# Experts sorted by row count on the chip: 18 keep a block of 128 rows, 14 share blocks in pairs, each in one half of the array's columns

## The chip, the cores and the metric

The kernel runs on one core of a Trainium2 chip. The metric is the device time of one execution in microseconds (us), as the median of several. All arrays are fp32. The engines are TensorE (PE, its weight loads PEld), VectorE (DVE), ScalarE (ACT), GpSimd (POOL), and SyncE (SP), which here only issues transfers.

## What is computed

The reference runs a mixing block (windowed attention, a linear recurrence, a delta-rule recurrence), puts 16 meta tokens ahead of the 1024 tokens, and then runs two layers. Each layer is a mixer followed by a mixture of experts over rows of 1024 numbers. The change is in the mixture of experts:

```python
p_g = softmax(xf @ wr_g + br_g); g_sel = argmax(p_g)            # 1 of 4 groups
logit_e = (xf @ wr_e + br_e).reshape(n_tok, 4, 8)               # 8 experts in a group
top_v, top_i = lax.top_k(sel, 2)                                # 2 experts for each row
counts = jnp.bincount(eid, length=32)                           # rows of each expert
...
def expert_block(args):                                         # D = 1024, hidden 256
    e, xb = args
    return (silu(xb @ w_gate[e]) * (xb @ w_up[e])) @ w_down[e]
...
out = jnp.zeros((n_tok + 1, D_)).at[row_tok].add(y * row_w[:, None])
```

Layer 0 has 1040 rows (2080 assignments to 32 experts), layer 1 has 1024 rows (2048 assignments). With the inputs used here the experts of layer 0 have between 32 and 107 rows and those of layer 1 between 29 and 111. Sorted by count, the 19th expert has 56 rows in layer 0 and 53 in layer 1, and no expert after it has more.

## The kernel before, in words

Five programs are written out by hand, one for each engine, and meet at semaphores. There is no scheduler: each engine runs its own list in order. For each of the two layers the lists hold the same stages.

**Route and table.** `pe_route` and its partners compute the router's logits. `dve_table` then finds the two experts of each row, counts the rows of each expert (`y.cnt`, with a matmul by ones), gives each assignment a slot (`dest` = block times 128 plus row), and builds `idx`, the list of source rows of each block, with 16 or 18 small matmuls by one-hot matrices (`row1`, `blk1`). Expert e owns block e, and what exceeds 128 rows goes to overflow blocks that run under a branch (`*_over`); none runs with these inputs.

**Experts.** The loop runs over 32 blocks of 128 rows. I call one pass of it an iteration. In iteration b TensorE first waits for the weights of block b (`y.m_we[b]`), then multiplies the rows with the gate and up weights (`pe_gate_up`, 8 matmuls of 128x512), transposes the hidden rows of block b-1 (`pe_hidden`), transposes the input rows of block b+1 (`pe_rows`, 8 transposes, which wait for their gather), and multiplies block b-1 with the down weights (`pe_down`, 4 matmuls of 128x512). So the weights of a block are in use until the end of the next iteration.

**Transfers of this stage.** The weights of one expert are 3,145,728 bytes. There are four weight buffers. SP's list is one queue: after the end of `pe_down` of block b it stores the output of block b (`sp_store`, 0.5 MB) and then loads the weights that go into the freed buffer:

```python
def sp_weights(e, y, b):                                         # L2052
    if b >= 4:
        e.wait_ge(*y.ex.full(("y", b - 4, 1)))
    e.dma_start(y.w[b % 4], io["w_exp"][y.n * NE + b]).then_inc(d_we[b % 4].sem, 16)
...
for b in range(NE):                                              # L2346, in sp_experts
    sp_store(e, y, b)
    if b + 4 < NE:
        sp_weights(e, y, b + 4)
```

The first three loads are issued as soon as routing has ended, before the table is made. The fourth waits for the gathers of blocks 0 and 1, whose buffers stand where it writes. GpSimd gathers the rows of each block with an indirect transfer on a queue of its own (`pool_experts`, three buffers). In layer 0, SP also loads the weights of the next stage inside the loop (`sp_latent_ahead`: `w_c` and `rope` at block 8, 3.2 MB together, and more in the last three blocks). After the experts GpSimd gathers the two outputs of each row and VectorE adds them (`*_combine`).

Of the kernel before, what the change touches and what calls it, by code (L numbers as in the profile page):

```python
# [14 lines left out]
P = 128  # L15
# [26 lines left out]
NBLK = NE + NOV  # L42
# [128 lines left out]
def build(nc, io):  # L171
    ctx = ExitStack()
    with ctx:
# [50 lines left out]
        m_fill = [d_fill.nth() for _ in range(NE, NBLK)][-1]  # L224
# [413 lines left out]
        def sp_first(e):  # L638
            e.dma_start(chan, io["chan"]).then_inc(d_chan.sem, 16)
            for i in range(NT):  # L640
                if i == NT // 2:
                    e.dma_start(w_view["q"], io["w_in_q"]).then_inc(d_win[0].sem, 16)
                e.dma_start(x_bufs[i], io["x"][P * i:P * (i + 1), :]).then_inc(d_row[i].sem, 16)
            e.dma_start(w_view["kv"], io["w_in_kv"]).then_inc(d_win[1].sem, 16)
            e.wait_ge(*pj.full(last_of["q"]))
            e.dma_start(w_view["ga"], io["w_in_ga"]).then_inc(d_win[0].sem, 16)
            e.wait_ge(*m_zero)
            for b in range(NE, NBLK):
# [899 lines left out]
        counts = take(32)  # L1548
        rstd = take(NS)
# [58 lines left out]
        def plan_layer(layer):  # L1608
# [15 lines left out]
            y.base_e, y.valid, y.upper = take(NE), take(y.ns), take(P)  # L1624
# [35 lines left out]
            y.ovx, y.ovs = take(NOV, NE), take(NOV)  # L1660
            y.rowi, y.blki, y.rowf, y.blkf = (take(y.ns, 2) for _ in range(4))
# [5 lines left out]
            if layer == 0:  # L1667
                y.to_exp, y.exp, y.before_in, y.hot, y.m_cnt = (signal("table_" + n) for n in
                                                               ("to_exp", "exp", "before", "hot", "counts"))
            else:  # L1670
                y.to_exp, y.exp, y.hot = layers[0].to_exp.after(2), layers[0].exp.after(2), layers[0].hot.after(2 * NS)
                y.before_in, y.m_cnt = layers[0].before_in.after(1), layers[0].m_cnt.after(1)
# [11 lines left out]
            y.m_xe = [d_xe[b % 3].nth() for b in range(NE)]  # L1684
            y.m_y = [d_y[b % 3].nth() for b in range(NE)]
            order = [(("x", 0, 0), "V"), (("x", 0, 1), "S")]
            for b in range(NE):
                order.append((("gu", b), "V"))
                if b:
                    order.append((("ht", b - 1), "S"))  # L1690
                if b + 1 < NE:
# [3 lines left out]
            order += [(("ht", NE - 1), "S"), (("y", NE - 1, 0), "V"), (("y", NE - 1, 1), "S")]  # L1695
            y.ex = Banks(banks, *y.rb.rest(), order)
            y.gated = layers[0].gated.after(NE) if layer else signal("expert_gate")
# [125 lines left out]
        def dve_ids(e, y):  # L1823
            e.wait_ge(*y.ids_g.at(1))
            for t, n in ((y.io32, NE), (y.io4, NG), (y.io128, P), (y.io48, NBLK)):
                e.tensor_copy(t, y.ci.bitcast(I32)[:, 0:n]).then_inc(*V.up())
            e.wait_ge(*y.ids_g.at(2))
            e.tensor_copy(y.tokf, y.tokid.bitcast(I32)).then_inc(*V.up())
            e.wait_ge(*V.last())
            e.tensor_tensor(y.tokf, y.tokf, y.valid, ALU.mult).then_inc(*V.up())  # L1830
            e.tensor_scalar(y.full, y.io32, float(P), float(P), ALU.mult, ALU.add).then_inc(*V.up())
            e.tensor_scalar(y.base_e, y.io32, float(P), None, ALU.mult).then_inc(*y.ids.up())
# [78 lines left out]
        def dve_table(e, y):  # L1911
# [65 lines left out]
            e.wait_ge(*y.tb.empty("count"))  # L1977
            n_more = (L - 1) // P
# [25 lines left out]

            e.tensor_tensor(y.ovx[0:1], bc_last(y.io48[0:1, 0:NOV], NE), bc_mid(y.cum[0:1], NOV), ALU.is_ge).then_inc(*V.up())
            after()
            e.tensor_reduce(y.ovs[0:1], y.ovx[0:1], AX.X, ALU.add).then_inc(*V.up())
            after()
            e.tensor_scalar(y.ovs[0:1], y.ovs[0:1], float(NE - 1), None, ALU.min).then_inc(*V.up())
            after()  # L2010
            e.tensor_copy(counts.bitcast(I32)[0:1, 1:1 + NOV], y.ovs[0:1]).then_inc(*V.up())
            e.tensor_copy(counts.bitcast(I32)[0:1, 0:1], y.cum[0:1, NE - 1:NE]).then_inc(*y.m_cnt.up())
# [12 lines left out]
            for s in range(ns):  # L2025
                for j in range(2):
                    e.tensor_scalar(y.row1[2 * s + j], y.io128, y.rowf[:, s, j:j + 1], None, ALU.is_equal).then_inc(*y.hot.up())
            e.wait_ge(*y.tb.full("idx"))
# [42 lines left out]
        def pe_gate_up(e, y, ring, b, xt, w):  # L2071
# [16 lines left out]
        def pe_down(e, y, ring, b, ht, w):  # L2088
            e.wait_ge(*ring.empty(("ht", b)))
            for hf in range(2):  # L2090
                key = ("y", b, hf)
                wait_all(e, ring.free(key))
                for k in range(2):
                    m = mm(e, ring.bank[key], ht[:, k, :], down_weights(w)[:, k, half_cols(hf)], k == 0, k == 1)
# [10 lines left out]
        def pe_experts(e, y):  # L2105
            def rows(b):
                e.wait_ge(*y.m_xe[b])
                pe_rows(e, y, y.ex, b, y.xe[b % 3])
            rows(0)
            for b in range(NE):  # L2110
                e.wait_ge(*y.m_we[b])
                pe_gate_up(e, y, y.ex, b, y.xt[b % 2], y.w[b % 4])
                if b:
                    pe_hidden(e, y, y.ex, b - 1, y.hb[(b - 1) % 2])
                if b + 1 < NE:
                    rows(b + 1)
                if b:
                    pe_down(e, y, y.ex, b - 1, y.ht[(b - 1) % 2], y.w[(b - 1) % 4])
            pe_hidden(e, y, y.ex, NE - 1, y.hb[(NE - 1) % 2])
            pe_down(e, y, y.ex, NE - 1, y.ht[(NE - 1) % 2], y.w[(NE - 1) % 4])  # L2120

        def act_experts(e, y):
# [17 lines left out]
            for b in range(NE):  # L2140
# [7 lines left out]
                if b + 1 < NE:  # L2148
# [5 lines left out]
            hidden(NE - 1)  # L2154
            out(NE - 1)

        def dve_experts(e, y):
# [12 lines left out]
            for b in range(NE):  # L2170
# [3 lines left out]
                if b + 1 < NE:  # L2174
# [3 lines left out]
            out(NE - 1)  # L2178
# [5 lines left out]
        def pool_experts(e, y):  # L2184
# [3 lines left out]
            for b in range(NE):  # L2188
                if b >= 3:
                    e.wait_ge(*y.ex.full(("x", b - 3, 1)))  # L2190
                gather(e, y.xe[b % 3], b, d_xe[b % 3].sem)

        def sp_store(e, y, b):
            e.wait_ge(*y.ex.empty(("y", b, 0)))
            e.wait_ge(*y.ex.empty(("y", b, 1)))
            e.dma_start(y_dram[P * b:P * (b + 1), :], y.y[b % 3]).then_inc(d_y[b % 3].sem, 16)

        def after_experts(y):
            return y.ex.totals + [y.gated.at(NE), y.m_cnt.at(1)] + y.m_y[-3:]
# [12 lines left out]
        def sp_over(e, y):  # L2212
            e.wait_ge(*y.m_cnt.at(1))

            def block(b):
# [5 lines left out]
                e.dma_start(y_dram[P * (NE + b):P * (NE + b + 1), :], y.y[2]).then_inc(y.d_over[2].sem, 16)  # L2221
            over_blocks(e, over_count(e), block)

        def pool_over(e, y):
            wait_all(e, after_experts(y))

            def block(b):
                if b:
                    e.wait_ge(*y.ov.full(("x", b - 1, 1)))
                gather(e, y.xe[2], NE + b, y.d_over[1].sem)  # L2230
# [4 lines left out]
        def pe_over(e, y):  # L2235
            e.wait_ge(*y.m_cnt.at(1))

            def block(b):
# [5 lines left out]
                pe_gate_up(e, y, y.ov, b, y.xt[b % 2], y.w[3])  # L2244
                pe_hidden(e, y, y.ov, b, y.hb[b % 2])
                pe_down(e, y, y.ov, b, y.ht[b % 2], y.w[3])
# [62 lines left out]
        AHEAD, SCALED_FROM = 8, 20  # L2309

        def sp_latent_ahead(e, b):
# [6 lines left out]
            if b == NE - 3:  # L2318
# [4 lines left out]
            if b == NE - 1:  # L2323
# [14 lines left out]
        def sp_experts(e, y):  # L2338
# [7 lines left out]
            for b in range(NE):  # L2346
                sp_store(e, y, b)
                if b + 4 < NE:
                    sp_weights(e, y, b + 4)
# [727 lines left out]
```

## Time and profile before

| | |
|---|---|
| median of 3 runs | 2323.11 us (2321.5 to 2327.37) |
| the profiled execution | 2324.18 us |
| its span in the profile | 2322.4 us |
| mean granted TensorE clock over the span | 0.951 |
| TensorE busy | 2113.1 us (91%) |
| DMA, mean over the span | 150 GB/s |
| weight transfers of the experts | 64 of 3072 KB |

The page cuts the span into 40 equal slices of 58 us. The expert stage of layer 0 runs from about 837 to 1206 us, that of layer 1 from about 1903 to 2274 us. A busy TensorE in the profile is one with a matmul in flight, and its clock is given as a share of 2.4 GHz: 1.00 is 2.4 GHz and 0.50 is 1.2 GHz.

### The profile page before, as it was taken

What the parts mean: (1) busy time and instruction counts of PE and PEld (TensorE: products, weight loads), DVE (VectorE), ACT (ScalarE), POOL (GpSimd) and SP (SyncE); (2) the same over time, 40 slices, a digit from 0 to 9 for tenths busy, and PEclk for the clock granted to TensorE, in tenths of its full rate; (3) what the DMA queues carried; (4) which work ended last, traced back from release to release, by engine and by line L of the source; (5) the groups of instructions that cost most, each with busy time, mean ns of one, the idle gap of its engine ahead of it and who ended that gap; (6) DMA issues with size and microseconds to landing.
All of it is one profiled execution on the core that took longest, in us unless ns stands there. A gap on an engine that the chain in (4) does not pass through costs nothing. (4 is left out here: it accounts for less than half of the span.)

```text
span 2322.4 us, 27487 instructions
## 1 busy us (share of the span) xinstructions
PE 2113.1 (91%) x10940; PEld 1215.0 (52%) x10940; DVE 825.7 (36%) x1853; ACT 557.9 (24%) x1349; POOL 198.9 (9%) x297
## 2 busy tenths in 40 slices
PE   8999999799989579999977999999999849999991
PEld 4545554686438344444435657767754324444440
DVE  1116549664434431111124533443431141111115
ACT  1013235232113111112213333333321101111112
POOL 0000002011522010000002000000000000000003
PEclk9999999899989779999998999999999869999996
DMA  3501000200211359999963000000100068999966
GB/s 127 217 23 37 19 2 3 75 4 3 77 55 47 150 213 369 390 398 369 367 237 123 7 1 1 1 1 1 73 13 37 36 253 306 369 370 365 370 263 245
DMA packets 46199, 349.30 MB, mean 150 GB/s; under 512 B 6256, under 2 KB 6576, under 8 KB 36208
## 3 DMA queue, kind: packets, MB, share of 16 engines
q1 hardware_dynamic: 32176, 296.97, 32.7%
q0 software_dynamic: 13888, 50.47, 6.2%
q8 instruction: 92, 1.51, 0.3%
q14 instruction: 43, 0.35, 0.0%
HBM read 292.82 MB, written 54.59 MB: 150 GB/s over the span
## 5 line engine op out<-in xcount | busy, mean ns | idle before, releaser
L202 PE MATMUL psum<-arena 128*128 128x512 f32 (+10 forms) x9392 | 1954.9, 387 | 109.1 <-DVE arena L1970 25.9
L202 PEld LDWEIGHTS psum<-arena 128*128 128x128 f32 (+3 forms) x9392 | 1042.4, 170 | 952.0 <-issue 839.0
L2101 DVE TENSOR_TENSOR arena<-psum,arena 128x256 f32<-128x256 f32 x64 | 27.2, 425 | 540.2 <-ACT arena L2145 540.2
L2181 POOL DMA_INDIRECT arena<-xn_rows,arena x64 | 60.2, 941 | 819.6 <-PE psum L2068 587.9
L2145 ACT ACTIVATE arena<-psum 128x256 f32<-128x256 f32 x64 | 24.7, 385 | 400.7 <-PE psum L202 400.7
L1522 ACT ACTIVATE arena<-arena 128x1024 f32<-128x1024 f32 x43 | 45.4, 1056 | 251.8 <-DVE arena L2836 101.6
L2749 ACT ACTIVATE arena<-psum,arena 128x1024 f32<-128x1024 f32 (+8 forms) x72 | 50.3, 700 | 188.5 <-DVE arena L2785 188.5
L2138 ACT ACTIVATE arena<-psum 128x512 f32<-128x512 f32 x64 | 38.3, 598 | 185.5 <-PE psum L202 185.5
L2068 PE MATMUL psum<-arena 128*128 128x128 f32 x512 | 68.2, 277 | 10.5 <-DMA arena<-xn_rows,arena 10.5
L1223 ACT ACTIVATE arena<-psum 128x256 f32<-128x256 f32 (+3 forms) x128 | 44.0, 356 | 105.4 <-PE psum L202 94.4
L2168 DVE COPY arena<-psum 128x512 f32<-128x512 f32 x64 | 44.3, 692 | 61.1 <-PE psum L202 61.1
L2068 PEld LDWEIGHTS psum<-arena 128*128 128x128 f32 x512 | 59.3, 144 | 11.8 <-DMA arena<-xn_rows,arena 10.8
L2126 ACT ACTIVATE arena<-psum 128x512 f32<-128x512 f32 x64 | 38.3, 598 | 93.8 <-PE psum L2068 93.8
L2778 DVE TENSOR_TENSOR psum<-psum,arena 128x128 f32<-128x128 f32 (+2 forms) x72 | 20.4, 283 | 103.5 <-PE psum L202 103.1
L2780 DVE TENSOR_REDUCE arena<-psum 128x1 f32<-128x1024 f32 (+8 forms) x72 | 50.8, 706 | 2.5
L2289 DVE SCALAR_TENSOR_TENSOR arena<-arena 128x1024 f32<-128x1024 f32 (+1 forms) x34 | 43.6, 1281 | 22.4 <-DMA arena<-expert_rows,arena 20.9
L2295 POOL DMA_INDIRECT arena<-expert_rows,arena x34 | 35.1, 1032 | 179.9 <-issue 127.2
L2801 DVE COPY arena<-psum 128x512 f32<-128x512 f32 (+3 forms) x48 | 22.9, 490 | 76.0 <-PE psum L2704 75.9
L2704 PE MATMUL psum<-arena 128*128 128x128 f32 x352 | 48.9, 273 | 0.0
L2161 DVE COPY arena<-psum 128x512 f32<-128x512 f32 x64 | 43.6, 681 | 12.3 <-PE psum L2068 12.3
L365 ACT ACTIVATE arena<-psum 128x512 f32<-128x512 f32 (+1 forms) x26 | 15.5, 597 | 127.3 <-PE psum L202 127.3
L623 DVE TENSOR_TENSOR arena<-psum,arena 128x512 f32<-128x512 f32 (+1 forms) x32 | 18.8, 650 | 62.5 <-PE psum L202 62.5
(289 smaller groups left out, 1282.1 us busy)
## 6 DMA issues: line engine op xcount, KB each, us to landing
arena<-in_w_exp SPq DMA_DIRECT2D x64, 3072.0 KB, 12.2
expert_rows<-arena SPq DMA_DIRECT2D x80, 512.0 KB, 3.8
arena<-in_x SPq DMA_DIRECT2D x16, 512.0 KB, 4.3
xn_rows<-arena SPq DMA_DIRECT2D x16, 512.0 KB, 2.6
arena<-in_w_out SPq DMA_DIRECT2D x8, 512.0 KB, 7.8
arena<-in_w_o SPq DMA_DIRECT2D x1, 4096.0 KB, 13.4
out<-arena SPq DMA_DIRECT2D x8, 512.0 KB, 5.5
arena<-in_rows SPq DMA_DIRECT2D x6, 512.0 KB, 6.2
```

Of the source, the lines that this page charges most:

```text
L202: return e.matmul(out, lhsT, rhs, start=start, stop=stop, skip_group_check=True)
L1223: e.activation(dst, src, ACT.Copy, bias=0.0).then_inc(*ring.drain((i, name), "S"))
L1522: return e.activation(junk, h[:, s, :], ACT.Square, accum_out=sq_sum[:, s:s + 1])
L2068: m = e.transpose(four(ring.bank[key])[:, k, :], xe[:, P * (4 * hf + k):P * (4 * hf + k + 1)], ident)
L2126: e.activation(y.xt[b % 2][:, 4:8, :], four(y.ex.bank[key]), ACT.Copy, bias=0.0).then_inc(*y.ex.drain(key, "S"))
L2161: e.tensor_copy(y.xt[b % 2][:, 0:4, :], four(y.ex.bank[key])).then_inc(*y.ex.drain(key, "V"))
L2168: e.tensor_copy(y.y[b % 3][:, half_cols(0)], y.ex.bank[key]).then_inc(*y.ex.drain(key, "V"))
L2181: e.indirect_dma_start(out=xe, out_offset=None, in_=xn_dram[:, :], in_offset=bass.IndirectOffsetOnAxis(idx.bitcast(I32)[:, block:block + 1 ...
L2289: e.scalar_tensor_tensor(out=h[0:n, s, :], in0=c[j][0:n, :], scalar=gates[0:n, s, j:j + 1], in1=h[0:n, s, :], op0=ALU.mult, op1=ALU.add).t ...
L2704: m = e.transpose(four(sd.bank[key])[:, j, :], pb[:, kp:kp + P], ident)
L2749: e.activation(pb[0:n, p0:p1], part_bank(key).bank[key][0:n, 0:p1 - p0], ACT.Exp, bias=mx[0:n, 0:1], scale=SCALE, accum_out=rsu[0:n, u:u + ...
L2780: e.tensor_reduce(mx[0:n, u:u + 1], bk[0:n, 0:p1 - p0], AX.X, ALU.max).then_inc(*V.up())
```

## The change

The table now ranks the experts by count (by comparing all pairs of a key made of the count and the expert's number), and also lists them in that order with VectorE's maximum-of-8 instructions (`by_count`, signalled eight experts at a time by `y.sorted`). Rank 0 to 17 get a block each. Ranks 18 to 31 share seven blocks in pairs, each expert in 64 of the 128 rows. The loop has NM = 25 blocks instead of 32, and pairs stand at blocks 3, 6, 9, 12, 16, 19 and 22. In a pair's block, `shares` splits each matmul in two: rows 0 to 63 with one expert's weights into partitions 0 to 63 of PSUM, rows 64 to 127 with the other's into partitions 64 to 127. Weights are loaded in the order of the blocks (`LOADED`), at an address that SP reads from `by_count`. Everything that follows from the counts of overflow blocks moves behind the one-hot matrices.

```diff
+N_BIG = 18
+N_PAIRS = (NE - N_BIG) // 2
+NM = N_BIG + N_PAIRS
+NBLK = NM + NOV
+PAIR_AT = (3, 6, 9, 12, 16, 19, 22)
+LOADED = [(_rank, _i) for _i in range(NM) for _rank in RANKS[_i]]
...
+            def eight(r, left):
+                e.max(y.k8, left).then_inc(*V.up())
+                after()
+                e.max_index(by_count.bitcast(U32)[:, 8 * r:8 * r + 8], y.k8, left).then_inc(*y.sorted.up())
...
+            e.scalar_tensor_tensor(out=y.key, in0=y.cnt, scalar=float(NE), in1=y.backward, op0=ALU.mult, op1=ALU.add).then_inc(*V.up())
+            after()
+            eight(0, y.key)
+            e.tensor_tensor(y.above, bc_mid(y.key, NE), bc_last(y.key, NE), ALU.is_gt).then_inc(*V.up())
+            after()
+            e.tensor_reduce(y.place, y.above, AX.X, ALU.add).then_inc(*V.up())
...
-        def sp_weights(e, y, b):
-            if b >= 4:
-                e.wait_ge(*y.ex.full(("y", b - 4, 1)))
-            e.dma_start(y.w[b % 4], io["w_exp"][y.n * NE + b]).then_inc(d_we[b % 4].sem, 16)
+        def sp_weights(e, y, n):
+            rank = LOADED[n][0]
+            if n >= 4:
+                e.wait_ge(*y.ex.full(("y", LOADED[n - 4][1], 1)))
+            e.wait_ge(*y.sorted.at(rank // 8 + 1))
+            ex = e.value_load(by_count.bitcast(I32)[0:1, rank:rank + 1], min_val=0, max_val=NE - 1)
+            e.dma_start(y.w[n % 4], io["w_exp"][bass.ds(ex + y.n * NE, 1)].rearrange("a p n -> (a p) n")).then_inc(d_we[n % 4].sem, 16)
...
+        def shares(ws):
+            return [(slice(0, P), ws[0])] if len(ws) == 1 else list(zip(HALVES, ws))
...
             for k in range(KD):
-                m = mm(e, ring.bank[key], xt[:, k, :], gu_weights(w)[:, k, :], k == 0, k == KD - 1)
+                for rows, w in shares(ws):
+                    m = mm(e, ring.bank[key][rows], xt[:, k, rows], gu_weights(w)[:, k, :], k == 0, k == KD - 1)
...
-            for b in range(NE):
+            for b in range(NM):
                 sp_store(e, y, b)
-                if b + 4 < NE:
-                    sp_weights(e, y, b + 4)
+                for n in y.of[b]:
+                    if n + 4 < NE:
+                        sp_weights(e, y, n + 4)
```

SP's list, in the stores and loads that follow blocks 3 and 4 of layer 0, before (L2196 is a store, L2055 a load of weights; `swa` is the semaphore of finished PSUM banks):

```order
42 L2196 DMA expert_rows<-arena 128x1024 [waits swa_out_s,swa_out_v]
43 L2055 DMA arena<-in_w_exp 128x6144 [waits swa]
44 L2196 DMA expert_rows<-arena 128x1024 [waits swa_out_s,swa_out_v]
45 L2055 DMA arena<-in_w_exp 128x6144 [waits swa]
```

The same place in the changed kernel, behind block 3, the first pair (L2263 is the store, L2112 a load, L2111 the read of the expert's number):

```order
64 L2263 DMA expert_rows<-arena 128x1024 [waits swa_out_s,swa_out_v]
65 L2111 TENSOR_LOAD arena [waits table_sorted,swa]
66 L2111 ISA x2
67 L2112 ISA
68 L2112 DMA arena<-in_w_exp 128x6144
69 L2111 TENSOR_LOAD arena [waits table_sorted,swa]
70 L2111 ISA x2
71 L2112 ISA
72 L2112 DMA arena<-in_w_exp 128x6144
73 L2263 DMA expert_rows<-arena 128x1024 [waits swa_out_s,swa_out_v]
```

Behind a pair two loads now stand in one place, and each load has four instructions ahead of it that it had not.

TensorE's list, iterations 3 and 4 of layer 0, before (L202 are the matmuls, L2068 the transposes of input rows, L2085 those of hidden rows):

```order
290 L2068 MATMUL psum<-arena 128x128 x8
291 L202 MATMUL psum<-arena 128x512 x12
292 L2085 MATMUL psum<-arena 128x128 x2
293 L2068 MATMUL psum<-arena 128x128 x8
294 L202 MATMUL psum<-arena 128x512 x12
295 L2085 MATMUL psum<-arena 128x128 x2
```

And now, with the pair in iteration 3 (L218, L2125 and L2147 are the same three lines):

```order
290 L2125 MATMUL psum<-arena 128x128 x8
291 L218 MATMUL psum<-arena 128x512 x4
292 L218 MATMUL psum<-arena 64x512 x16
293 L2147 MATMUL psum<-arena 128x128 x2
294 L2125 MATMUL psum<-arena 128x128 x8
295 L218 MATMUL psum<-arena 128x512 x12
296 L2147 MATMUL psum<-arena 128x128 x2
297 L2125 MATMUL psum<-arena 128x128 x8
298 L218 MATMUL psum<-arena 64x512 x8
299 L218 MATMUL psum<-arena 128x512 x8
```

The 8 matmuls of a pair's gate and up are 16 of half the columns, and the 4 of its down product are 8, one iteration later.

VectorE's list, between the count and the one-hot matrices of layer 0, now. Rows 522 to 531 are new; what follows is as before:

```order
521 L2002 COPY arena<-psum 128x32
522 L2005 SCALAR_TENSOR_TENSOR arena<-arena 128x32
523 L1994 MAX arena<-arena 128x8
524 L1996 MAX_INDEX arena<-arena 128x8
525 L2008 TENSOR_TENSOR arena<-arena 128x1024
526 L2010 TENSOR_REDUCE arena<-arena 128x32
527 L2013 TENSOR_SCALAR arena<-arena 128x32
528 L2015 TENSOR_SCALAR arena<-arena 128x32
529 L2016 TENSOR_SCALAR arena<-arena 128x32
530 L2018 SCALAR_TENSOR_TENSOR arena<-arena 128x32
531 L2019 TENSOR_TENSOR arena<-arena 128x32
532 L2022 TENSOR_TENSOR arena<-arena 128x256
```

The five instructions on the overflow blocks, L2005 to L2012 before, now stand behind the one-hot matrices together with three more rounds of the sort (14 instructions ahead of the copy of `idx`).

## Rows read from the trace of the kernel before

**Rows 1.** The page: engines, and the span in 40 slices.
```profile
span 2322.4 us, 27487 instructions
PE 2113.1 (91%) x10940; PEld 1215.0 (52%) x10940; DVE 825.7 (36%) x1853; ACT 557.9 (24%) x1349; POOL 198.9 (9%) x297
PEclk9999999899989779999998999999999869999996
DMA  3501000200211359999963000000100068999966
```

**Rows 2.** The chain that ended last, layer 1: start us, us, what.
```profile
1934.83 10.32 PE psum L202 x24
...
2002.40 0.87 PE psum L2068 x8
2003.27 10.32 PE psum L202 x24
2013.81 0.87 PE psum L2068 x8
...
2274.36 5.08 DMA expert_rows<-arena
2280.95 0.94 POOL arena L2295
```

**Rows 3.** Windows: PE, PEld, DVE, ACT, POOL busy, clock, DMA share, GB/s.
```profile
1870.00:1885.00 15.00, 2.31 (x6) 1.85 (x6) 11.40 (x41) 0.21 (x1) 0.00 (x0) 0.50 0.99 427
...
1950.00:2000.00 50.00, 50.00 (x148) 24.28 (x147) 8.56 (x16) 7.73 (x17) 3.75 (x4) 1.00 0.96 365
```

**Rows 4.** Timeline of SP in layer 1: start us, us, engine, line, transfer.
```profile
1938.98 0.33 SPq L2196 DMA_DIRECT2D expert_rows<-arena  x1
1939.36 0.52 SPq L2055 DMA_DIRECT2D arena<-in_w_exp  x1
```

**Rows 5.** Weight transfers L2055: the first three of layer 1, then 1950 to 2200.
```profile
L2055 SPq DMA_DIRECT2D arena<-in_w_exp x3: 333/432/433, 1863.5 to 1864.3; - x3
DMA to landing us min/median/max: 10.3/17.3/24.1
...
DMA to landing us min/median/max: 10.7/12.4/13.4
```

**Rows 6.** TensorE by form: column halves alternating (668 to 677 us), one alone (225 to 250 us).
```profile
L202 PE MATMUL psum<-arena 128*64 128x512 f32 x40 | 8.8, 592 | 0.0
...
L202 PE MATMUL psum<-arena 128*64 128x512 f32 x32 | 13.9, 594 | 0.0
```

**Rows 7.** Timelines at the first expert iteration, layer 0 (834 us) and layer 1.
```profile
837.36 8.62 PE L202 MATMUL psum<-arena 128*128 128x512 f32 x16 [0.78 <-ACT arena L2126]
...
1903.41 9.77 PE L202 MATMUL psum<-arena 128*128 128x512 f32 x16 [0.78 <-ACT arena L2126]
```

**Rows 8.** Timeline: TensorE after a wait of 9.9 us; and windows there, columns as rows 3.
```profile
686.42 3.56 PE L202 MATMUL psum<-arena 16*128 16x16 f32 x16 [9.93 <-DVE arena L1764]
...
672.00:676.00 4.00, 4.00 (x22) 1.29 (x18) 0.00 (x0) 0.00 (x0) 0.00 (x0) 1.00 0.00 0
680.00:693.00 13.00, 5.71 (x22) 4.27 (x23) 5.25 (x17) 2.22 (x7) 0.95 (x7) 0.50 0.52 175
```

**Rows 9.** Timeline of the table in layer 1.
```profile
1878.00 0.18 DVE L1976 COPY arena<-psum 128x32 f32<-128x32 f32 x1
...
1882.90 0.42 DVE L2000 TENSOR_REDUCE arena<-arena 128x8 f32<-128x256 f32 x1
...
1883.56 0.68 DVE L2005 TENSOR_TENSOR arena<-arena 1x512 f32<-1x512 f32 x1
...
1885.33 0.15 DVE L2015 TENSOR_SCALAR arena<-arena 128x16 int32<-128x16 int32 x1
...
1888.13 3.22 DVE L2027 TENSOR_SCALAR arena<-arena 128x128 f32<-128x128 f32 x16
1888.46 7.06 PE L202 MATMUL psum<-arena 128*128 128x48 f32 x32 [10.57 <-DVE arena L2027]
```

More of the change, by code:

```diff
@@ L41 @@
 NOV = (2 * L) // P
-NBLK = NE + NOV
+N_BIG = 18
[3 more added lines that the diff above has]
+PAIR_AT = (3, 6, 9, 12, 16, 19, 22)
+SEQ, RANKS = [], []
+for _i in range(NM):
+    _pairs = sum(_at < _i for _at in PAIR_AT)
+    if _i in PAIR_AT:
+        SEQ.append(N_BIG + _pairs)
+        RANKS.append((N_BIG + 2 * _pairs, N_BIG + 2 * _pairs + 1))
+    else:
+        SEQ.append(_i - _pairs)
+        RANKS.append((_i - _pairs,))
+LOADED = [(_rank, _i) for _i in range(NM) for _rank in RANKS[_i]]
 SLOTS = NBLK * P
@@ L223, in build @@
         m_chan = d_chan.nth()
-        m_fill = [d_fill.nth() for _ in range(NE, NBLK)][-1]
+        m_fill = [d_fill.nth() for _ in range(NM, NBLK)][-1]
         def keep(e, out, in_, pattern, base, mult, op, fill):
@@ L647, in sp_first @@
             e.wait_ge(*m_zero)
-            for b in range(NE, NBLK):
+            for b in range(NM, NBLK):
                 e.dma_start(y_dram[P * b:P * (b + 1), :], zero_rows).then_inc(d_fill.sem, 16)
@@ L1548, in build @@
         counts = take(32)
+        by_count = take(NE)
         rstd = take(NS)
@@ L1660, in plan_layer @@
             y.ovx, y.ovs = take(NOV, NE), take(NOV)
+            y.key, y.left, y.k8, y.above = take(NE), take(NE), take(8), take(NE, NE)
+            y.place, y.small, y.base_e, y.less = take(NE), take(NE), take(NE), take(NE)
             y.rowi, y.blki, y.rowf, y.blkf = (take(y.ns, 2) for _ in range(4))
@@ L1667, in plan_layer @@
             if layer == 0:
-                y.to_exp, y.exp, y.before_in, y.hot, y.m_cnt = (signal("table_" + n) for n in
-                                                               ("to_exp", "exp", "before", "hot", "counts"))
+                y.to_exp, y.exp, y.before_in, y.hot, y.m_cnt, y.sorted = (signal("table_" + n) for n in
+                                                                         ("to_exp", "exp", "before", "hot", "counts", "sorted"))
             else:
                 y.to_exp, y.exp, y.hot = layers[0].to_exp.after(2), layers[0].exp.after(2), layers[0].hot.after(2 * NS)
-                y.before_in, y.m_cnt = layers[0].before_in.after(1), layers[0].m_cnt.after(1)
+                y.before_in, y.m_cnt, y.sorted = layers[0].before_in.after(1), layers[0].m_cnt.after(1), layers[0].sorted.after(NE // 8)
             top[0] = base_route
@@ L2027, in dve_table @@
                     e.tensor_scalar(y.row1[2 * s + j], y.io128, y.rowf[:, s, j:j + 1], None, ALU.is_equal).then_inc(*y.hot.up())
+            for r in range(1, NE // 8):
+                before = y.key if r == 1 else y.left
+                e.wait_ge(*y.sorted.at(r))
+                e.scalar_tensor_tensor(out=y.left, in0=before, scalar=y.k8[:, 7:8], in1=before, op0=ALU.is_lt, op1=ALU.mult).then_inc(*V.up())
+                after()
+                eight(r, y.left)
+            e.tensor_tensor(y.ovx[0:1], bc_last(y.io48[0:1, 0:NOV], NE), bc_mid(y.cum[0:1], NOV), ALU.is_ge).then_inc(*V.up())
+            after()
+            e.tensor_reduce(y.ovs[0:1], y.ovx[0:1], AX.X, ALU.add).then_inc(*V.up())
+            after()
+            e.tensor_scalar(y.ovs[0:1], y.ovs[0:1], float(NE - 1), None, ALU.min).then_inc(*V.up())
+            after()
+            e.tensor_copy(counts.bitcast(I32)[0:1, 1:1 + NOV], y.ovs[0:1]).then_inc(*V.up())
+            e.tensor_copy(counts.bitcast(I32)[0:1, 0:1], y.cum[0:1, NE - 1:NE]).then_inc(*y.m_cnt.up())
             e.wait_ge(*y.tb.full("idx"))
@@ L2105, in pe_experts, with weights @@
         def pe_experts(e, y):
+            def weights(b):
+                return [y.w[n % 4] for n in y.of[b]]
             def rows(b):
@@ L2139, in act_experts @@
             rows(0)
-            for b in range(NE):
+            for b in range(NM):
                 key = ("gu", b)
@@ L2169, in dve_experts @@
             rows(0)
-            for b in range(NE):
+            for b in range(NM):
                 if b >= 2:
@@ L2177, in dve_experts @@
                     out(b - 1)
[L2178 removed]
+            out(NM - 1)
         def gather(e, xe, block, sem):
@@ L2187, in pool_experts @@
                 e.wait_ge(*y.m_xs[p])
-            for b in range(NE):
+            for b in range(NM):
                 if b >= 3:
                     e.wait_ge(*y.ex.full(("x", b - 3, 1)))
-                gather(e, y.xe[b % 3], b, d_xe[b % 3].sem)
+                gather(e, y.xe[b % 3], SEQ[b], d_xe[b % 3].sem)
         def sp_store(e, y, b):
@@ L2317, in sp_latent_ahead @@
                 e.dma_start(rope_cs, io["rope"]).then_inc(d_lc.sem, 16)
-            if b == NE - 3:
+            if b == NM - 3:
+                assert {n % 4 for b_ in range(b + 1, NM) for n in y.of[b_]} == {2, 3}
                 assert top_uq <= base_b2 + 2 * WF
```

87 lines of the change are left out of this document (47 added, 40 removed).

## The prediction

> **What bounds the kernel now.** I read the page first. TensorE is busy for 91% of the span, and in the slices of the two expert stages both TensorE's clock and the DMA share stand at 9 tenths [rows 1]. So there are two candidates for the bound there. The chain of waits settles which: in layer 1 it is TensorE alone, one iteration every 11.41 us (2002.40 to 2013.81), of which 10.32 us are the 12 matmuls of 128x512 and the rest transposes [rows 2]. The windows show how near the other is: TensorE 50.00 of 50 us, and the DMA engines at 0.96 [rows 3]. Per iteration that is 0.96 x 11.41 = 10.9 us of DMA time for one load of weights, one store and one gather. While only weights moved, the rate was 427 GB/s [rows 3]; three loads issued together landed after 10.3, 17.3 and 24.1 us by their own issue, each issued 0.43 us after the last [rows 5]. So they are served one after the other, 7.35 us each, with about 2.95 us of latency around one. The store and the gather then take 10.9 - 7.35 = 3.5 us, some 1.75 us each.
>
> **What the change takes away.** Seven iterations per layer, 7 x 11.41 = 79.9 us, twice. It stands or falls with two other questions: does a pair's block cost TensorE one iteration, and do its two sets of weights come in time?
>
> **A pair's block on TensorE.** The kernel before already has this form, in its output projection: 40 records of half the columns, the halves in turn, took 8.8 us, 0.22 us each, where 32 records of one half alone took 13.9 us, 0.434 us each [rows 6]. A full-width record takes 10.32/24 = 0.43 us [rows 2]. So the two halves run at once and a pair costs 24 x (0.44 - 0.43) = 0.24 us more than a single. I take 0.3 us, for the change between the two forms. One thing is new: in the projection both halves stream the same operand, here each its own expert's weights.
>
> **When weights are wanted.** This is the term that decides. Before, the load for block b is issued when block b-4 is done, at the end of iteration b-3, and is wanted at the start of iteration b: a lead of two iterations, 22.8 us, against 1.1 us to issue and 10.7 to 13.4 us to land [rows 4, 5]. In the changed order four experts ahead are only three blocks ahead. Every load now has a lead of one iteration, 11.41 us.
> - A single: from the end of `pe_down` the store is issued 0.7 us later and the load at 1.1 us (1938.98 and 1939.36 [rows 4]; `pe_down` is the first 8 records of the piece that begins at 1934.83, so it ends at 1934.83 + 8 x 0.43 = 1938.27 [rows 2]). Now SP first reads the expert's number. No row shows that step by itself. It is not below nothing; from above, GpSimd's first transfer stands 1.5 us behind the landing of the last store, with such a read, a branch and a row of waits between (2274.36 + 5.08 to 2280.95) [rows 2]. I take 1.0 us. Then 2.1 + 10.8 = 12.9 us against 11.41: a wait of 1.5 us.
> - A pair: both loads are issued behind the previous pair's store. The second lands 0.43 + 17.3 us after the first is issued [rows 5], plus 1.75 us for the gather that falls into that time and 0.3 us left of the store: 2.1 + 17.7 + 2.0 = 21.8 us. The wait of 1.5 us for the single between is inside this. So TensorE stands still for about 9 us ahead of the pair.
>
> **The clock.** After a wait of 9.93 us the granted clock was 0.50 (1.2 GHz) where it had been 1.00 before it [rows 8]. When the expert stage begins, after a longer wait, the 16 records of the first gate and up took 8.62 us in layer 0 and 9.77 us in layer 1 instead of 16 x 0.43 = 6.9 us [rows 7]. So a pair reached after such a wait costs 1.7 to 2.9 us more; I take 2.3.
>
> **One cycle of three blocks** (pair, single, single; four experts): the pair's iteration 11.41 + 0.3 + 2.3 = 14.0, the next 11.41, then 21.8 to the next pair, 47.2 us, where four iterations took 45.6. So the cycle loses 1.6 us though it runs one iteration less. Per layer, now against before:
> - Blocks 0 to 3: two iterations and one of 12.9, +1.5.
> - 3 to 6: a cycle without the clock's part, 44.9, -0.7.
> - 6 to 9, 9 to 12, 16 to 19: +1.6 each, +4.8.
> - 12 to 16: 14.0 + 11.4, then the weights of block 16, of which the second can only be issued after block 13 and is served behind the first: 21.8 + 7.35 + 1.75 for one more gather + 1.9 for one more store and what is left of its latency = 32.8; 58.2 against 57.1, +1.1.
> - 19 to 22: as a cycle, without one gather, 45.4, -0.2.
> - 22 to the end: 14.0 + 12.6 against 34.2, -7.6: here the removed iteration is kept.
>
> Sum: -1.1 us per layer.
>
> **The start of the stage.** The first loads were issued 32 us ahead of the gathers, under the table. Now they wait for the count to be sorted, at 1878.2 + 0.7 us [rows 9]. With SP's read they are issued at about 1880 and land at 1890, 1898 and 1905, in time, but the last one now meets the gathers: 2 us. The table itself: a product over 128x1024 and its reduction, each about 1.2 us (0.42 us for 256 elements, 0.68 for 512 [rows 9], carried on in a line), and eight small ones, 1.5 us, plus 0.6 us further down; 1.8 us leave (1883.56 to 1885.33) and 0.2 us by narrower matrices: +2.5 us. The three rounds of the sort and what moved behind them, 3.9 us, lie under TensorE's one-hot matmuls, which end 4.2 us after VectorE (1888.13 + 3.22 against 1888.46 + 7.06) [rows 9]. Without that cover they would cost 3.9 us more. Start: +4.6 us per layer.
>
> **Layer 0's own load.** `w_c` and `rope`, 3.2 MB, are issued at block 8, ahead of the pair of block 12. The lead of two iterations hid them; now they push that pair back by about 6.8 us, a little less than one load.
>
> **Sum:** 2 x (4.6 - 1.1) + 6.8 = 13.8 us on the profiled execution's 2324.18 us, 2338. The median of the runs lies 1 us under it: **2337 us**. Overflow blocks stay away: no expert that is paired has more than 56 rows.
>
> **Bounds.** The 21.8 us reach from 19.8 (no gather in the way, or no read by SP) to 23.5 (single loads that took 13.4 us instead of 10.8 [rows 5]). There are six such waits per layer, so 12 x -2.0 = -24 to 12 x 1.7 = +20 us. The clock's part reaches from 1.7 to 2.9 us, -7 to +7. A pair's own cost is small. They don't all fall on one side.
>
> **Rivals.**
> 1. *The pairs' weights come in time or nearly so: faster.* For it: the DMA engines need only 32 x 7.35 + 25 x 3.5 = 323 us per layer, less than the 365 us of 32 iterations, and work queued behind a running transfer loses no latency. Against it: one load's buffer is free only one iteration ahead, and nothing in the change adds a buffer. It decides from 20.6 us down (21.8 - 13.8/12). At 18.5 us from done to landed, 12 x 3.3 = 40 us are gained: 2298.
> 2. *The clock stays up through the waits.* Then 12 x 2.3 = 28 us less: 2310. Against it stands the 0.50 after 9.93 us [rows 8]. The Trainium skill, TensorE: Matmul & The Clock Gate, HAM oscillation, says that a wait for DMA between bursts of matmuls sends the array back to the slower clock; by that rule this rival is out, and the trace agrees.
> 3. *The halves don't run at once when their streams differ.* Each pair then costs 12 x 2 x 0.43 = 10.3 us more, 14 times: 2480. Against it [rows 6].
> 4. *It doesn't do what it says:* a paired expert has over 64 rows and an overflow block runs, one iteration and a serial load, some 35 us for each. The counts speak against it.
>
> 5. *Weights move no faster than in the steady stage,* 365 GB/s, though alone they moved at 427 [rows 3]. A load then takes 8.6 us instead of 7.35, the second of a pair lands 2.5 us later, 12 x 2.5 = 30 us: 2368. Against it: at 365 GB/s nothing asked for more, and the three first loads are timed [rows 5]. The Trainium skill, DMA: Bandwidth & Descriptors, Specifications, names about 358 GB/s as the most that one core gets from HBM; by that a load would take 8.8 us and the time would be 2372. The trace disagrees with it, by its 427.
>
> **Chances.** My forecast, waits ahead of pairs of about 9 us with the low clock behind them: 0.68. Rival 1: 0.18. Rival 2: 0.05. Rivals 3, 4 and 5: 0.03 each. The likeliest one's own range is 2316 to 2358. To leave out no more than 2 in 10 the range reaches into rival 1: **2306 to 2358 us**. A measurement tells this kernel from no change at about 0.3%, 7 us. Within the forecast's case about 7 in 10 lie above that, 2 or 3 in 10 within it. Slower 0.57 (with rivals 3 to 5), same 0.22, faster 0.21 (rivals 1 and 2, and the lower edge of the forecast).
>
> **What would show it.** In the new profile: 64 loads of weights and 50 gathers; records of 128*64 at 0.22 us; TensorE idle about 9 us ahead of blocks 6, 9, 12, 16, 19 and 22, released by DMA from `in_w_exp`, 15 us in layer 0 at block 12; granted clock 0.50 just after each; DMA share below 0.9 between; the first gate and up 4 to 5 us later. If the idle time ahead of pairs is under 6 us, or the clock doesn't fall, I am wrong to the faster side; if iterations of pairs last 20 us with TensorE busy, to the slower.

## The result, and the profile after

| | before | changed |
|---|---|---|
| median | 2323.11 us (7 runs, 2319.05 to 2328.49) | 2338.2 us (7 runs, 2330.93 to 2344.84) |
| ratio to before | | 1.0063, 95% interval 1.0046 to 1.0081 |
| span of the profiled execution | 2322.4 us | 2331.6 us |
| mean granted clock | 0.951 | 0.927 |
| TensorE busy | 2113.1 us (91%) | 1983.4 us (85%) |

The kernel became slower by 0.6%, though TensorE is busy for 130 us less. The page of the changed kernel, with the same lines as [rows 1]:

```profile
span 2331.6 us, 27355 instructions
PE 1983.4 (85%) x10800; PEld 1123.1 (48%) x10800; DVE 806.8 (35%) x1847; ACT 532.8 (23%) x1293; POOL 188.3 (8%) x283
PEclk9999999999989678989988999999999959889996
DMA  3501000200211278888863000000100067888776
```

In the slices of the expert stages the DMA share went from 9 tenths to 8 and 7, and TensorE's clock is no longer steady at 9. Neither engine is full. The timeline of TensorE in layer 1 shows one cycle of three blocks (pair, single, single), with each wait before a row in brackets ("issue" is a wait for which this view names no releaser; what it was for is shown below):

```profile
1968.29 3.65 PE L218 MATMUL psum<-arena 128*64 128x512 f32 x16
1973.09 7.13 PE L218 MATMUL psum<-arena 128*128 128x512 f32 x16 [1.15 <-DMA arena<-in_w_exp]
...
1994.71 9.37 PE L218 MATMUL psum<-arena 128*64 128x512 f32 x32 [9.96 <-issue]
...
2016.64 3.65 PE L218 MATMUL psum<-arena 128*64 128x512 f32 x16
2020.73 7.13 PE L218 MATMUL psum<-arena 128*128 128x512 f32 x16 [0.43 <-DMA arena<-in_w_exp]
...
2041.97 9.63 PE L218 MATMUL psum<-arena 128*64 128x512 f32 x32 [9.57 <-issue]
```

From pair to pair it is 2041.97 - 1994.71 = 47.3 us for three blocks, where four iterations took 45.6 us [rows 2]. Ahead of the pair TensorE waits 9.6 to 10 us, and the pair's first 32 records then take 9.4 and 9.6 us. After the short wait ahead of block 3 they took 7.1 us:

```profile
1948.64 7.09 PE L218 MATMUL psum<-arena 128*64 128x512 f32 x32 [0.88 <-issue]
```

The granted clock, the last column but two of these windows, is 1.00 (2.4 GHz) behind the short wait and 0.50 (1.2 GHz) behind the long one:

```profile
1948.60:1955.60 7.00, 6.96 (x32) 2.62 (x32) 0.00 (x0) 0.00 (x0) 0.00 (x0) 1.00 0.98 369
1994.70:1999.00 4.30, 4.29 (x10) 1.37 (x12) 0.00 (x0) 0.00 (x0) 0.00 (x0) 0.50 0.98 421
```

Where the weights are in that time is seen on SP's timeline, with the view of the two transfers issued at 1973.8 and 1975.2 below it, who waited for them (us, times) and when they landed:

```profile
1972.66 0.33 SPq L2263 DMA_DIRECT2D expert_rows<-arena  x1
1973.81 1.76 SPq L2112 DMA_DIRECT2D arena<-in_w_exp  x2
...
  PEld psum L218: 10.8, 1
  PE psum L218: 10.0, 1
...
DMA to landing us min/median/max: 11.0/15.2/19.4
```

The down product of the pair before ended at 1968.29 + 3.65 = 1971.94. The second load landed at 1975.2 + 19.4 = 1994.6, and TensorE went on at 1994.71. It is that landing that TensorE waits for.

### The profile page after: what moved, and what is told of

It reads as the page before. It is cut to its first block and busy times, and to the rows that moved or that the text cites. A ratio compares the mean times of both kernels' runs of the same rounds, so it can differ in the third digit from the quotient of the medians.

```text
span 2331.6 us, 27355 instructions
## 1 busy us (share of the span) xinstructions
PE 1983.4 (85%) x10800; PEld 1123.1 (48%) x10800; DVE 806.8 (35%) x1847; ACT 532.8 (23%) x1293; POOL 188.3 (8%) x283
## 5 line engine op out<-in xcount | busy, mean ns | idle before, releaser
L218 PE MATMUL psum<-arena 64*64 64x64 f32 (+10 forms) x9392 | 1836.0, 392 | 246.4 <-issue 137.1
L218 PEld LDWEIGHTS psum<-arena 128*128 128x128 f32 (+3 forms) x9392 | 968.2, 166 | 1054.9 <-issue 911.9
L2164 DVE TENSOR_TENSOR arena<-psum,arena 128x256 f32<-128x256 f32 x50 | 21.2, 425 | 586.8 <-ACT arena L2212 578.1
L2212 ACT ACTIVATE arena<-psum 128x256 f32<-128x256 f32 x50 | 19.2, 385 | 476.9 <-PE psum L218 476.9
L2248 POOL DMA_INDIRECT arena<-xn_rows,arena x50 | 47.1, 943 | 822.9 <-PE psum L2125 587.1
L1538 ACT ACTIVATE arena<-arena 128x1024 f32<-128x1024 f32 x43 | 45.4, 1056 | 250.7 <-DVE arena L2905 101.6
L2125 PE MATMUL psum<-arena 128*128 128x128 f32 x400 | 53.7, 279 | 14.6 <-DMA arena<-xn_rows,arena 14.6
L2205 ACT ACTIVATE arena<-psum 128x512 f32<-128x512 f32 x50 | 29.9, 597 | 147.9 <-PE psum L218 147.9
L2125 PEld LDWEIGHTS psum<-arena 128*128 128x128 f32 x400 | 46.6, 144 | 15.9 <-DMA arena<-xn_rows,arena 14.9
L2235 DVE COPY arena<-psum 128x512 f32<-128x512 f32 x50 | 34.6, 692 | 53.6 <-PE psum L218 53.6
L2193 ACT ACTIVATE arena<-psum 128x512 f32<-128x512 f32 x50 | 29.9, 598 | 97.8 <-PE psum L2125 97.8
L2870 DVE COPY arena<-psum 128x512 f32<-128x512 f32 (+3 forms) x48 | 22.8, 489 | 76.0 <-PE psum L2773 75.9
L2773 PE MATMUL psum<-arena 128*128 128x128 f32 x352 | 48.9, 273 | 0.0
L2773 PEld LDWEIGHTS psum<-arena 128*128 128x128 f32 x352 | 40.5, 141 | 0.8 <-DVE arena L2863 0.8
L585 ACT ACTIVATE arena<-arena 128x256 f32<-128x256 f32 (+1 forms) x64 | 30.8, 482 | 42.3 <-DVE arena L646 42.3
```

Source lines behind the costliest of these rows:

```text
L218: return e.matmul(out, lhsT, rhs, start=start, stop=stop, skip_group_check=True)
L585: e.activation(pm[:, j, c0:], pm[:, j, c0:], ACT.Exp, bias=nm[:, j:j + 1], accum_out=rs[:, j:j + 1]).then_inc(*S.up())
L1538: return e.activation(junk, h[:, s, :], ACT.Square, accum_out=sq_sum[:, s:s + 1])
L2125: m = e.transpose(four(ring.bank[key])[:, k, :], xe[:, P * (4 * hf + k):P * (4 * hf + k + 1)], ident)
L2235: e.tensor_copy(y.y[b % 3][:, half_cols(0)], y.ex.bank[key]).then_inc(*y.ex.drain(key, "V"))
L2248: e.indirect_dma_start(out=xe, out_offset=None, in_=xn_dram[:, :], in_offset=bass.IndirectOffsetOnAxis(idx.bitcast(I32)[:, block:block + 1 ...
```

## The experiments

The ratios are to the kernel before, timed again beside the experiments: 2324.36 us beside the first four, 2323.86 us beside the last four.

**1. The sort alone.** The change with `N_BIG = 32` and `PAIR_AT = ()`: the table, the loads at addresses read from it, but 32 blocks of one expert.

> Only the sort, the loads at addresses read from it and the moved overflow instructions are left: 32 blocks of one expert each, no pairs. If the change costs what it costs through the lead of the loads, this one pays only the later start, 4 to 5 us per layer, and the lead is two iterations again, so no wait stands in the loop: iterations of 11.41 us, 2332 us (2328 to 2337). If reading the expert's number on SP costs along the way, each of 64 loads adds about 1 us on the path: iterations above 12 us and about 2390 us.

Measured: 2333.37 us (9 runs), ratio 1.0039 (1.0024 to 1.0054). Iterations in the loop last 11.4 us (1934.58 to 1945.98), and the first gate and up starts later within its layer:

```profile
1883.41 2.31 PE L218 MATMUL psum<-arena 128*128 128x256 f32 x6 [12.48 <-DVE arena L1990]
...
1916.66 8.70 PE L218 MATMUL psum<-arena 128*128 128x512 f32 x16 [0.78 <-ACT arena L2193]
...
1934.58 1.04 PE L2125 MATMUL psum<-arena 128*128 128x128 f32 x8
...
1945.98 1.04 PE L2125 MATMUL psum<-arena 128*128 128x128 f32 x8
```

From the count's matmuls to the first gate and up it is 33.25 us, where it was 27.84 us before (1875.57 to 1903.41). In layer 0 it is 33.5 us against 29.6 us. So the sort costs its start, about 9 us in all, and nothing along the way, though every load has SP's read in front.

**2. The second load of a pair made small.**

```diff
+            cols = slice(0, 64) if n and LOADED[n][1] == LOADED[n - 1][1] else slice(0, WF)
-            e.dma_start(y.w[n % 4], io["w_exp"][bass.ds(ex + y.n * NE, 1)]...)
+            e.dma_start(y.w[n % 4][:, cols], io["w_exp"][bass.ds(ex + y.n * NE, 1), :, cols]...)
```

> Pairs as in the change, but of the second expert's weights only the first 64 of 6144 columns are loaded; its half of the block multiplies with whatever the buffer holds. If the waits ahead of pairs are the time of the second load within a lead of one iteration, they fall from about 9 us to 1.5 us, the granted clock stays at 1.00, iterations average about 12.1 us, and the time is about 2211 us (2195 to 2230). If the pair's own form or the fewer blocks cause the waits, it stays near 2338 us.

Measured: 2211.35 us (4 runs), ratio 0.9526 (0.9507 to 0.9544). The pair's form, the two halves and the 25 blocks are as in the change; 14 transfers of 3 MB are all but gone, and 127 us with them. The waits ahead of eleven of the twelve pairs fell to 1.1 us or less. One stayed: at block 12 of layer 0, which `w_c` and `rope` delay, TensorE still waited 7.65 us, and the clock fell:

```profile
989.80 9.23 PE L218 MATMUL psum<-arena 128*64 128x512 f32 x32 [7.65 <-DMA arena<-in_w_exp]
...
1996.20 7.09 PE L218 MATMUL psum<-arena 128*64 128x512 f32 x32 [0.55 <-DMA arena<-in_w_exp]
```

This shows that the other waits are the time of the second transfer. It does not tell a queue that has too much to do from one that is given its work too late.

**3. Matmuls that fill the wait.**

```diff
+                if len(y.of[b]) == 2 and b > 3:
+                    wait_all(e, y.ex.free(("gu", b)))
+                    for s in range(8):
+                        mm(e, y.ex.bank[("gu", b)], ident, h[:, s, 0:512], True, True)
                 for n in y.of[b]:
                     e.wait_ge(*y.m_we[n])
```

> The change with 8 extra matmuls of 128x512 ahead of each wait for a pair's weights from block 6 on; they write into the bank that gate and up will fill from scratch, and last 6.9 us of the 7.6 to 15 us of wait. The result is the same. If the clock that falls in the wait costs 2 to 3 us at each of twelve pairs, those pairs' gate and up take 7.1 us again and the time falls by about 27 us to 2311 us (2305 to 2320). If the slower clock is hidden in waits that follow, the time stays at 2338 us within 4 us.

Measured: 2316.9 us (12 runs), ratio 0.9971 (0.9958 to 0.9984): 21 us faster than the change, where 27 were expected, and a little faster than the kernel before. Two pairs of layer 0 show both the effect and its limit. At block 6 only 2.7 us of the wait are left, and the pair takes 7.09 us. At block 12, where the wait is longest, 8.6 us are left, and there the clock still falls:

```profile
924.64 7.09 PE L218 MATMUL psum<-arena 128*64 128x512 f32 x32 [2.71 <-issue]
...
1020.17 9.89 PE L218 MATMUL psum<-arena 128*64 128x512 f32 x32 [8.60 <-issue]
...
1104.20 8.83 PE L218 MATMUL psum<-arena 128*128 128x512 f32 x16 [2.23 <-DMA arena<-in_w_exp]
...
1974.79 8.80 PE L218 MATMUL psum<-arena 128*128 128x512 f32 x16 [3.21 <-DMA arena<-in_w_exp]
```

The last two rows are singles: behind waits of 2.23 and 3.21 us they took 1.7 us more than 7.13, though no pair behind a wait of 2.76 us or less was slow. That closes the sum. In the changed kernel the first 32 records of the twelve pairs last 26.4 us longer than 12 x 7.09; here three pieces are left that lose 2.8 + 1.7 + 1.7 = 6.2 us. The difference is 20 us, and 21 were measured. So the clock's part is real.

**4. The same bytes, asked for earlier.** Each expert's weights come in two transfers. Gate and up (2 MB) go into their part of the buffer when the gate and up matmuls of the block before it there are done, down (1 MB) when its down matmuls are.

```diff
-                e.wait_ge(*y.ex.full(("y", LOADED[n - 4][1], 1)))
+                e.wait_ge(*y.ex.full(("y", LOADED[n - 4][1], 1) if down else ("gu", LOADED[n - 4][1])))
...
+            cols, sem = ((slice(0, KD * 2 * DE), d_we), (slice(KD * 2 * DE, WF), d_wd))[down]
...
+            for b in range(NM + 1):
+                if b < NM:
+                    for n in y.of[b]:
+                        if n + 4 < NE:
+                            sp_weights(e, y, n + 4, 0)
+                if b:
+                    sp_store(e, y, b - 1)
+                    for n in y.of[b - 1]:
+                        if n + 4 < NE:
+                            sp_weights(e, y, n + 4, 1)
```

> The change with each expert's weights in two transfers: gate and up (2 MB) into their buffer as soon as the gate and up matmuls of the block before it there are done, down (1 MB) after its down matmuls. The bytes are the same, the lead of the larger part grows from 11.4 to about 27 us. If the lead is what the change lacks, the stage becomes bound by the DMA engines (323 us of work per layer against 370 us that the loop takes now), the waits shrink below 5 us, and the time falls to about 2248 us (2225 to 2280), under the kernel before. If the DMA engines can't give more (rival: contention, not lead), it stays above 2325 us.

Measured: 2192.22 us (4 runs), ratio 0.943 (0.9414 to 0.9447). The direction was right, and the size was far too small: I had taken the DMA engines' work for 323 us per layer, and the loop of layer 1 now takes less than that. The first gate and up starts at 1853.18 and the last down product at 2145.14:

```profile
1853.18 8.76 PE L218 MATMUL psum<-arena 128*128 128x512 f32 x16 [0.78 <-ACT arena L2199]
...
2145.14 3.67 PE L218 MATMUL psum<-arena 128*128 128x512 f32 x8 [0.79 <-issue]
```

That is 295.6 us for 25 blocks, 11.8 us each. In layer 0, which loads 3.2 MB more, it is 305.4 us (844.31 to 1146.06 + 3.67). The windows, with the columns of [rows 3], show what the engines can move:

```profile
1910.00:1960.00 50.00, 49.97 (x178) 22.39 (x178) 8.55 (x16) 8.10 (x17) 3.75 (x4) 1.00 1.01 425
1960.00:2010.00 50.00, 50.00 (x179) 22.15 (x176) 8.54 (x16) 7.59 (x16) 3.75 (x4) 1.00 1.01 425
```

With loads, stores and gathers together the rate is 425 GB/s, against 365 GB/s at a share of 0.96 before [rows 3]. TensorE is busy for all of it, at 2.4 GHz.

**5. A fifth buffer, in layer 1 alone.** The transfers are whole again; in layer 1 there is room for one more buffer, and loads run five experts ahead. Layer 0 is left as in the change.

```diff
+            y.nw = 4 + layer
+            if layer:
+                y.w.append(take(WF))
...
-                    if n + 4 < NE:
-                        sp_weights(e, y, n + 4)
+                    if n + y.nw < NE:
+                        sp_weights(e, y, n + y.nw)
```

> The change with a fifth weight buffer in layer 1 alone (there is no room for it in layer 0, which stays as a control), transfers unsplit. If the lead is the cause, one load of each pair is now issued an iteration earlier and only one is left behind: the waits ahead of pairs fall to 1.5 us or less in layer 1 and stay at 9 us in layer 0, layer 1's loop falls from 370 us to about 303 us, and the time from 2338 to about 2271 us (2262 to 2285). If splitting the transfers was what helped in the run before, and not the lead, it stays above 2325 us.

Measured: 2278.2 us (4 runs), ratio 0.9801 (0.9777 to 0.9826). The longest of TensorE's waits stayed in layer 0 and shrank in layer 1 (the first two rows are pairs of layer 0, the others of layer 1):

```profile
923.37 9.06 PE L218 MATMUL psum<-arena 128*64 128x512 f32 x32 [9.29 <-issue]
970.93 9.17 PE L218 MATMUL psum<-arena 128*64 128x512 f32 x32 [9.92 <-issue]
...
1989.53 7.09 PE L218 MATMUL psum<-arena 128*64 128x512 f32 x32 [0.52 <-issue]
2028.77 9.31 PE L218 MATMUL psum<-arena 128*64 128x512 f32 x32 [4.34 <-issue]
```

Layer 1's loop went from 370.1 us to 310.5 us (1919.99 to 2226.78 + 3.70), against about 303 expected: at blocks 9 and 19 waits of 4.3 and 3.4 us were left, and the clock fell there. Layer 0's loop went from 377.9 to 374.2 us (843.38 to 1213.86 + 3.70). So in the same kernel the layer with more lead gains 60 us. The other, whose code is as in the change, differs by 4 us, no more than single executions do.

**6. Both experts of a pair in one half of the columns.**

```diff
-            return [(slice(0, P), ws[0])] if len(ws) == 1 else list(zip(HALVES, ws))
+            return [(slice(0, P), ws[0])] if len(ws) == 1 else [(HALVES[0], w) for w in ws]
```

> The change with both experts of a pair in the same half of the array's columns (the rows of the second are not computed, its products overwrite those of the first). If the halves run at once only when they are different halves, a record takes 0.43 us instead of 0.22 us, each pair costs 24 x 0.43 = 10.3 us more, and the time is 2338 + 14 x 10.3 = 2482 us (2465 to 2490), since the loads of the next pair wait for the pair's end. If narrow matmuls are short wherever they stand, it stays at 2338 us.

Measured: 2472.97 us (2 runs), ratio 1.0647 (1.0622 to 1.0672). The 32 records of a pair's gate and up took 13.92 us at the full clock, 0.435 us each, twice the 7.09 us of the change; behind a wait of 9.95 us they took 15.74 us:

```profile
878.69 13.92 PE L218 MATMUL psum<-arena 128*64 128x512 f32 x32 [0.52 <-issue]
...
933.80 15.74 PE L218 MATMUL psum<-arena 128*64 128x512 f32 x32 [9.95 <-issue]
```

So here two narrow fp32 matmuls run at once only in different halves. By the 7.09 us of the change they do so with different streams.

**7. Split transfers without pairs.** Experiment 4 with `N_BIG = 32`, `PAIR_AT = ()`.

> Split transfers as in the run before, but 32 blocks of one expert, no pairs. If TensorE alone bounds that loop, the longer lead gives nothing: iterations of 11.41 us and 2333 us (2328 to 2338), as with the sort alone. If the split transfers are better in themselves (fewer conflicts, an earlier start), the time falls below 2325 us.

Measured: 2335.52 us (5 runs), ratio 1.0041 (1.0023 to 1.0059), the same as the sort alone (1.0039). The longer lead gives nothing where TensorE is the bound, and no cost or gain of the split in itself is seen. The gain of experiment 4 is that of the pairs.

**8. The third load behind the gathers.** Experiment 4, with the loads of expert 2 issued behind the landing of the first two gathers.

> The split version with the third expert's first load issued behind the first two gathers instead of ahead of them. If the gathers at the start of the stage are late because a load shares the DMA engines with them (TensorE waits 7.9 us for them where it waited 5.3 us before), they land 2 to 2.5 us earlier per layer and the time falls from 2192 to about 2188 us. If the load is then late for iteration 2, it is 2192 us or more.

Measured: 2186.53 us (5 runs), ratio 0.941 (0.9395 to 0.9426), 5.7 us less than experiment 4. The intervals of the two ratios overlap, but all five runs lie under the four of experiment 4, and the rows agree: TensorE waited 4.95 us for the first gather of layer 0 instead of 6.93 us, and in layer 1 4.61 us instead of 7.90 us:

```profile
1838.22 1.97 PE L2127 MATMUL psum<-arena 128*128 128x128 f32 x8 [4.61 <-DMA arena<-xn_rows,arena]
```

The same row of experiment 4:

```profile
1850.44 1.97 PE L2127 MATMUL psum<-arena 128*128 128x128 f32 x8 [7.90 <-DMA arena<-xn_rows,arena]
```

This version beats both kernels: 137.3 us, 5.9%, under the kernel before.

## Why the prediction came out right, step by step

**The pair's block.** Right. 32 records in 7.09 us is 0.22 us each, as in [rows 6], and an iteration of a pair at the full clock is 11.6 to 11.7 us. Experiment 6 shows what rival 3 would have cost: 135 us, where I had worked out 144.

**The lead.** Right, and shown by experiments 2, 4 and 5. From the end of a pair's down product to the next pair's first matmul I gave 21.8 us. In layer 1 it was 22.8 (1971.94 to 1994.71) and 21.7 us (2020.29 to 2041.97). SP's read costs 0.8 us and not 1.0: the load is issued 1.15 us behind the store (1972.66, 1973.81) where it was 0.38 us [rows 4]. The second load of a pair is issued 1.4 us behind the first, though, where I had kept the 0.43 us of before. Over both layers, without the waits at block 16 and the one that `w_c` delays, nine such stretches last 21.1 to 23.1 us, 22.1 on average. The two errors, -0.2 and +1.0 us, don't cancel. With a gather of 1.2 us (see the mis-sized step below) instead of 1.75 the terms give 22.1 us, an estimate that counts the later issue in full, which no run tests. The waits of 1.5 us ahead of singles were mostly 0.4 to 0.7 us; three were 0.9, 1.2 and 1.6 us.

**The clock.** Right in kind, and about right in size: 9.37 to 10.08 us for five of layer 1's six slow pairs and 8.42 us for the last, against 7.09, so 1.3 to 3.0 us, on average 2.4, where I took 2.3. In layer 0 it was 1.4 to 2.9 us. By experiment 3 the effect on the time is 21 us, with three places where the clock still fell.

**One cycle.** 47.3 us against the 47.2 us forecast, but that one is among the closest: the five such cycles without `w_c` last 47.0 to 48.9 us. The stretch from block 3 to 6 lasts 45.8 us in layer 0 and 46.1 us in layer 1 where I had 44.9, that from 19 to 22 lasts 46.4 and 47.7 us where I had 45.4, and that from 12 to 16 lasts 57.4 and 57.6 us where I had 58.2.

**The sum by layer.** It needs five rows of before that are not in the groups (the count's matmuls and the last down product of each layer, and layer 1's wait for its first gather):

```profile
807.77 2.53 PE L202 MATMUL psum<-arena 128*128 128x288 f32 x6 [13.40 <-DVE arena L1970]
...
1202.74 3.70 PE L202 MATMUL psum<-arena 128*128 128x512 f32 x8 [0.74 <-ACT arena L2131]
...
1875.57 2.31 PE L202 MATMUL psum<-arena 128*128 128x256 f32 x6 [12.49 <-DVE arena L1970]
...
1900.66 1.97 PE L2068 MATMUL psum<-arena 128*128 128x128 f32 x8 [5.14 <-DMA arena<-xn_rows,arena]
...
2269.95 3.70 PE L202 MATMUL psum<-arena 128*128 128x512 f32 x8 [0.74 <-ACT arena L2131]
```

And the same places of the changed kernel, with the first gate and up of each layer and the longest wait:

```profile
802.96 2.53 PE L218 MATMUL psum<-arena 128*128 128x288 f32 x6 [13.39 <-DVE arena L1990]
836.57 9.91 PE L218 MATMUL psum<-arena 128*128 128x512 f32 x16 [0.78 <-ACT arena L2193]
...
1020.20 8.52 PE L218 MATMUL psum<-arena 128*64 128x512 f32 x32 [15.35 <-issue]
...
1210.77 3.70 PE L218 MATMUL psum<-arena 128*128 128x512 f32 x8 [0.74 <-ACT arena L2198]
1880.79 2.31 PE L218 MATMUL psum<-arena 128*128 128x256 f32 x6 [12.45 <-DVE arena L1990]
1896.22 7.05 PE L218 MATMUL psum<-arena 128*128 128x41 f32 x32 [13.12 <-DVE arena L2064]
1911.05 1.97 PE L2125 MATMUL psum<-arena 128*128 128x128 f32 x8 [7.79 <-DMA arena<-xn_rows,arena]
...
1913.80 8.90 PE L218 MATMUL psum<-arena 128*128 128x512 f32 x16 [0.78 <-ACT arena L2193]
...
2280.21 3.70 PE L218 MATMUL psum<-arena 128*128 128x512 f32 x8 [0.74 <-ACT arena L2198]
```

| term | forecast | measured |
|---|---|---|
| start, layer 0 | +4.6 | 33.6 against 29.6: +4.0 |
| start, layer 1 | +4.6 | 33.0 against 27.8: +5.2 |
| loop, layer 0 | -1.1 + 6.8 = +5.7 | 377.9 against 369.1: +8.8 |
| loop, layer 1 | -1.1 | 370.1 against 370.2: -0.1 |
| sum | +13.8 | +17.9 |

The start came out by its terms. From the count's matmuls to the one-hot matmuls it is 15.4 us in layer 1 (1880.79 to 1896.22) where it was 12.9 (1875.57 to 1888.46 [rows 9]): +2.5 us, as forecast, and as much in layer 0. The wait for the first gather, forecast 2 us longer, grew by 2.7 us in layer 1 (5.14 to 7.79) and by 1.5 in layer 0 (5.33 to 6.81).

`w_c` did push the pair of block 12 back, to a wait of 15.35 us. From the end of the pair's down product before it that is 27.4 us, against 22.2 us at the same place in layer 1: 5.2 us, where I had 6.8.

That layer 1's loop is off by only 1.0 us is in part luck. Its stretches from block 3 to block 22 take 293.7 us, 3.6 more than the 290.1 of the forecast; the start up to block 3 and the end after block 22 came out 2.6 us shorter than forecast. In layer 0 the stretches take 299.7 us against 296.9 with its own load, and the start up to block 3 is 0.8 us longer than forecast; the first gate and up alone took 9.91 us where it had taken 8.62 [rows 7]. Why the stretches between pairs are longer in layer 0 than in layer 1 is not shown.

The span grew by only 9.2 us, and not 17.9, since stages whose code is the same came out shorter in the profiled execution of the changed kernel: 4.8 us ahead of layer 0's table (802.96 against 807.77), 2.8 us between the layers' expert stages and tables, 1.1 us at the end. Single executions of one kernel spread over 9 us before and 14 us now (the table of the result). The medians differ by 15.1 us.

**The step that was mis-sized.** The store and the gather were priced at 3.5 us of DMA time per iteration, from the DMA share of 0.96. Experiment 4 moved everything at 425 GB/s, so there one load, one store and one gather, 4.19 MB, take 9.9 us and not 10.9, of which the store and the gather are 2.5 us, some 1.2 us each. In the prediction this stood in rival 1 (323 us per layer; by 425 GB/s it is 126.9 MB, 299 us) and in the 2 us of contention in the pair's wait. It changed little there, 0.5 us of 21.8, because that wait is mostly the two loads' own time, but the expectation of experiment 4, which rested on it, was 56 us too high. The Trainium skill (DMA: Bandwidth & Descriptors, Specifications), whose figure of about 358 GB/s I set beside rival 5, gives it as 716 GB/s of a stack divided by its two cores. It is a core's share and I took it for a limit of a core that runs alone: this program has one core, and moved 425 GB/s.

## What to carry to other kernels

When blocks are merged, count the lead of each prefetch in iterations again: four buffers that were four blocks ahead are three blocks ahead once a block takes two of them, and the lead can halve while the work shrinks. Free a buffer in parts, each when its last reader is done, before adding buffers. Here a wait of some 10 us ahead of a burst of matmuls cost some 2 us more than itself, through the clock.

## What I had not expected of the hardware

- The busy share of the DMA engines isn't how full they are. At 365 GB/s it stood at 0.96; the same mix ran at 425 GB/s and 1.01, 16% more from a share that seemed to leave 4%.
- Eight matmuls of 128x512 that compute nothing, ahead of twelve pairs, made the changed kernel 21 us faster.
- Reading a number from SBUF on SP and using it in a transfer's address adds 0.8 us to one load and 1.0 us to the distance between two. With two iterations of lead it is not seen in the time at all (experiment 1).
